# A hybrid encoder block: input projections that start with the landing of x, turns of two chunks at a time, and queries from unsplit operands

### What is the reference?

```python
def rms_norm(x, gain):
    xf = x.astype(jnp.float32)
    y = xf * lax.rsqrt(jnp.mean(xf * xf, axis=-1, keepdims=True) + NORM_EPS)
    return (y * gain.astype(jnp.float32)).astype(x.dtype)
...
    u = rms_norm(h, norm_mix)
    proj = u @ w_in
    dn_qkv, dn_z, dn_b, dn_a, at_q, at_k, at_v, gate_dn, gate_at = split_cols(proj, IN_SPLITS)

    qkv = jax.nn.silu(centred_depthwise_conv(dn_qkv, dn_conv_w))
    dq, dk_, dv_ = split_cols(qkv, (DN_QK_HEADS * DN_DK, DN_QK_HEADS * DN_DK, DN_V_HEADS * DN_DV))
    dq = jnp.repeat(l2_norm(dq.reshape(bsz, n, DN_QK_HEADS, DN_DK)), rep, axis=2)
    dk_ = jnp.repeat(l2_norm(dk_.reshape(bsz, n, DN_QK_HEADS, DN_DK)), rep, axis=2)
```

### Which lines change?

`phase_head` goes away, and its work moves to the front of `phase_wide`. TensorE multiplies x times gain, split into high and low, as soon as each x tile is there: the products of the first two weight tiles go along with the landing of x, the second two steps behind the first. The sum of squares is made beside them, and the root multiplies the results of the projections, on VectorE, instead of x. That scaled result goes into a buffer in SBUF, from which the taps now read, so the PSUM banks come free before the taps. A turn handles eight chunks in four transposes, two chunks to a transpose (three pieces for a tile, where it was seven pieces of three transposes), is stored by two transfers, and stands about one weight tile later. The query tiles are one product over 176 columns with unsplit float32 operands, from places loaded ahead, in place of three float32r products. The parts of the softplus series are spread over several tiles. x lands in four rotating places that use the buffer of the keys. The diff, cut to its core:

```diff
--- before.py
+++ after.py
...
+TURNS, TURN_PAIRS, TURNED = 3, 4, CH + HALF_P
+def pairs_of(c):
+    return [(n, n + 1 < NCH) for n in range(2 * TURN_PAIRS * c, min(2 * TURN_PAIRS * (c + 1), NCH), 2)]
 
 
...
@@ -422,15 +331,15 @@
     for t, (kind, j) in enumerate(TILES_A):
         if kind == "k":
             for c in range(3):
-                put(KT * (t + 2) + 1 + c, "ones", t, c)
-            for c in range(SLOTS):
-                put(KT * (t + 2) + 6 + c, "turn", t, c)
+                put(KT * (t + 2) + 2 + c, "ones", t, c)
+            for c in range(TURNS):
+                put(KT * (t + 3) + 2 * c, "turn", t, c)
         elif kind == "v":
-            for c in range(SLOTS):
-                put(KT * (t + 1) + 7 + c, "turn", t, c)
+            for c in range(TURNS):
+                put(KT * {QKH + VH - 1: Q_AT - QKH + 1, QKH + VH: Q_AT}.get(t, t + 2) + 1 + 2 * c, "turn", t, c)
     for c in range(2):
-        put(KT + 2 + c, "ab", 0, c)
-    put(2 * KT + 6, "sums", 0, 0)
+        put(2 * KT + 5 + c, "ab", 0, c)
+    put(6 * KT + 5, "sums", 0, 0)
     for c in range(2):
         put(KT * Q_AT + 6 + c, "qones", 0, c)
     for i, n in enumerate(ORDER):
...
+XS, LAG = 4, 2
...
+    def query_place(q):
+        return (ring.stage[:, 1, :], r[:, 0:D_MODEL], ring.stage[:, 0, :], sq[:, 0:D_MODEL])[q]
...
+        rstd, acc = sb(nc, ctx, "wd_rstd", [P, WIDE]), sb(nc, ctx, "wd_acc", [P, WIDE])
+        acc_of = lambda sl, shift=0: acc[:, sl * WIN + PAD + shift:sl * WIN + PAD + shift + LEN]
...
+        x_in = [kT[:, i, 0:WIDE] for i in range(XS)]
...
+                for k in range(KT):
+                    if k >= XS:
+                        e.wait_ge(S.hd_squared, k - XS + 1)
+                        e.wait_ge(S.hd_low, k - XS + 1)
+                        e.wait_ge(S.hd_own, k - XS + 1)
+                    e.dma_start(x_in[k % XS], io["x"][k]).then_inc(x_landed[k % XS], 16)
+                    if k == 0:
+                        e.dma_start(ct["gains"][:, :], io["gains"]).then_inc(S.hd_gains, 16)
+                    if k in (0, 2):
+                        ring.load(e, k // 2)
...
-                        for i in range(PER):
-                            at = (PER * c + i) * CH
-                            ins = e.transpose(bank[0:CH, i * P:(i + 1) * P], src[:, at:at + CH], ct["ident"][:, :])
+                        for i, (first, both) in enumerate(pairs_of(c)):
+                            out = bank[:, i * P:(i + 1) * P]
+                            if both:
+                                ins = e.transpose(out[0:TURNED, :], src[:, first * CH:first * CH + TURNED], ct["ident"][:, :])
+                            else:
+                                ins = e.transpose(out[0:CH, :], src[:, first * CH:(first + 1) * CH], ct["ident"][:, :])
...
+                def product(t, k, w_parts):
+                    if is_query(t):
+                        ins = e.matmul(q_bank(t)[:, 0:WIN], w_parts[:, k, :], u_own[:, k, :], start=(k == 0), stop=(k == KT - 1))
+                        if k == KT - 1:
+                            ins.then_inc(S.wd_q_used, 1)
+                        return
+                    wh, wl = w_parts
                     m = wh.shape[2]
-                    if t >= 2:
-                        acc_taken(e, t - 2)
+                    for n, (w, xs) in enumerate(((wh, u[0]), (wh, u[1]), (wl, u[0]))):
+                        for b in range(3):
+                            ins = e.matmul(acc_bank(t, b)[0:m, 0:SPAN], w[:, k, :], xs[:, k, b * SPAN:(b + 1) * SPAN], start=(k == 0 and n == 0), stop=(k == KT - 1 and n == 2))
+                    if k == KT - 1:
+                        ins.then_inc(ring.used, 1)
+                def sums_of_squares(b):
+                    cols = slice(b * BANK, min((b + 1) * BANK, WIDE))
+                    return e.matmul(last_sums if b == 2 else core.ps[6 + b], ct["ones"][:, :], acc[:, cols], start=True, stop=True)
+                e.wait_ge(S.hd_eps, 1)
+                first = weights(0)
+                for step in range(KT + LAG):
+                    if step < KT:
+                        e.wait_ge(S.hd_high, step + 1)
+                        e.wait_ge(S.hd_low, step + 1)
+                        product(0, step, first)
+                    if step == LAG:
+                        second = weights(1)
+                    if step >= LAG:
+                        product(1, step - LAG, second)
+                    if step == KT + LAG - 2:
+                        e.wait_ge(S.hd_added, KT - 1)
+                        acc_taken(e, 0)
+                        sums_of_squares(2)
+                        sums_of_squares(0)
+                        sums_of_squares(1).then_inc(S.hd_summed, 1)
+                e.wait_ge(S.hd_const, ALL_CONST)
+                for t in range(2, NA):
+                    own = weights(t)
+                    acc_empty(e, t)
+                    if t == Q_AT - QKH:
+                        e.wait_ge(S.hd_own_done, 1)
+                    if t == 2:
+                        e.wait_ge(S.hd_logged, 1)
                     for k in range(KT):
-                        for n, (w, xs) in enumerate(((wh, u[0]), (wh, u[1]), (wl, u[0]))):
-                            for b in range(1 if kind_of(t) == "q" else 3):
-                                c1 = WIN if kind_of(t) == "q" else SPAN
-                                ins = e.matmul(acc_bank(t, b)[0:m, 0:c1], w[:, k, :], xs[:, k, b * SPAN:b * SPAN + c1], start=(k == 0 and n == 0), stop=(k == KT - 1 and n == 2))
-                        if k == KT - 1:
-                            ins.then_inc(ring.used, 1)
+                        product(t, k, own)
...
+                def log(cols, sums):
+                    e.activation(rstd[:, cols], sums, ACT.Ln, bias=ct["eps"][:, 0:1], scale=1.0 / D_MODEL).then_inc(S.hd_logged, 1)
+                e.wait_ge(S.hd_gains, 16)
+                for k in range(KT):
+                    e.wait_ge(x_landed[k % XS], 16 * (k // XS) + 16)
+                    e.activation(u[0][:, k, :], x_in[k % XS], ACT.Copy, scale=ct["gains"][:, G_MIX + k:G_MIX + k + 1]).then_inc(S.hd_high, 1)
+                    if k >= 2:
+                        e.wait_ge(S.hd_added, max(1, k - 2))
+                    e.activation(s[k % 2][:, 0:WIDE], x_in[k % XS], ACT.Square).then_inc(S.hd_squared, 1)
+                    if k in (0, 2):
+                        ring.high(e, k // 2)
+                e.wait_ge(S.hd_added, KT - 1)
+                front(0)
+                ring.high(e, 2)
+                e.wait_ge(S.hd_summed, 1)
+                log(slice(2 * BANK, WIDE), last_sums)
+                log(slice(0, 2 * BANK), core.psum[:, 6 * BANK:8 * BANK])
+                e.wait_ge(S.hd_logged, 2)
+                e.activation(rstd[:, :], rstd[:, :], ACT.Exp, scale=-0.5).then_inc(S.hd_rooted, 1)
...
+                def scaled(t):
+                    kind, j = TILES_A[t]
+                    if is_query(t):
+                        return
+                    product_done(e, t)
+                    if is_conv(t):
+                        after(e, S.wd_tapped, convs.index(t))
+                    if is_conv(t):
+                        ins = e.tensor_tensor(by_span(acc[:, :]), acc_all(t), by_span(rstd[:, :]), ALU.mult)
+                    else:
+                        ins = e.tensor_tensor(by_bank((ak if kind == "ak" else av)[:, j, :]), acc_tokens(t), tokens(by_span(rstd[:, :])), ALU.mult)
+                    ins.then_inc(acc_free[t % 2], 1)
...
+                def taps(t, between):
                     e.wait_ge(S.wd_centred, convs.index(t) + 1)
                     shifts = [o for o in range(-PAD, PAD + 1) if o]
                     for o in shifts:
+                        if o == 1 and between:
+                            scores(between.pop(0))
                         for sl in range(1 if kind_of(t) == "q" else GROUPS):
                             own = y[:, sl * LEN:(sl + 1) * LEN]
-                            ins = e.scalar_tensor_tensor(own, acc_slot(t, sl, o), ct["taps"][:, conv_no(t), sl, PAD + o:PAD + o + 1], own, ALU.mult, ALU.add)
+                            ins = e.scalar_tensor_tensor(own, acc_slot(t, sl, o) if is_query(t) else acc_of(sl, o), ct["taps"][:, conv_no(t), sl, PAD + o:PAD + o + 1], own, ALU.mult, ALU.add)
                         if o != shifts[-1]:
                             tap_steps.then(ins)
-                    ins.then_inc(acc_free[t % 2], 1)
+                    ins.then_inc(S.wd_tapped, 1)
...
+                e.memset(ct["eps"][:, :], EPS)
+                e.memset(ct["ones"][:, :], 1.0).then_inc(S.hd_eps, 1)
+                e.wait_ge(S.hd_gains, 16)
+                for k in range(KT):
+                    e.wait_ge(x_landed[k % XS], 16 * (k // XS) + 16)
+                    e.wait_ge(S.hd_high, k + 1)
```

(140 more changed lines are left out.)

118 lines of the change are left out of this document (76 added, 42 removed).

### Where does the old version spend its time?

One profiled execution on the slowest core, in us unless ns is written; L12 is line 12 of the kernel. 1 busy time (PEld: TensorE's weight loads), 2 busy tenths in 40 slices (PEclk: granted clock), 3 DMA queues, 4 the chain that ended last, 5 costly groups with the idle time before them and its releaser, 6 DMA issues. The chain is left out here.

```text
span 954.3 us, 14402 instructions; the slowest of 8 cores (927.0 to 954.3 us)
## 1 busy us (share of the span) xinstructions
PE 845.9 (89%) x5663; PEld 754.4 (79%) x5663; DVE 425.5 (45%) x815; ACT 338.2 (35%) x542; POOL 261.3 (27%) x246
## 2 busy tenths in 40 slices
PE   4069899989986999769999997798999999999998
PEld 2049789778876877658688876687899999999998
DVE  4817675464464232176598950554453211110003
ACT  3423778644554422543443342232102031110003
POOL 0531000213240343100899920486820000000000
PEclk9579999999997999877888889799999999999999
DMA  8011132343334323997622236397414766777771
GB/s 248 6 31 37 31 90 60 85 83 75 79 97 112 103 74 92 233 248 244 176 74 67 67 115 128 77 202 163 113 29 131 223 221 212 227 225 224 224 231 55
DMA packets 82006, 124.35 MB, mean 130 GB/s; under 512 B 34390, under 2 KB 54825, under 8 KB 81563
## 3 DMA queue, kind: packets, MB, share of 16 engines
q1 hardware_dynamic: 72259, 94.67, 36.9%
q10 hardware_dynamic: 9680, 28.76, 11.3%
HBM read 105.68 MB, written 15.97 MB: 127 GB/s over the span
## 5 line engine op out<-in xcount | busy, mean ns | idle before, releaser
L638 PE MATMUL psum<-u_hi,wa_hi 128*128 128x352 f32 (+2 forms) x440 | 111.9, 355 | 35.7 <-PEq L324 32.1
L799 DVE SCALAR_TENSOR_TENSOR w_shared<-psum,ct_taps,w_shared 128x171 f32<-128x171 f32 x304 | 98.1, 389 | 45.0 <-ACT w_shared L658 43.2
L638 PEld LDWEIGHTS psum<-u_hi,wa_hi 128*128 128x128 f32 (+1 forms) x440 | 72.3, 189 | 57.6 <-issue 47.6
L638 PE MATMUL psum<-u_hi,wa_lo 128*128 128x352 f32 (+2 forms) x440 | 99.0, 326 | 0.0
L638 PE MATMUL psum<-u_lo,wa_hi 128*128 128x352 f32 (+2 forms) x440 | 98.8, 325 | 0.0
L920 POOL TENSOR_TENSOR wd_system<-wd_decay,ct_strict 57x456 f32<-57x456 f32 x21 | 23.4, 1113 | 216.3 <-ACT wd_decay L699 147.0
L638 PEld LDWEIGHTS psum<-u_lo,wa_hi 128*128 128x128 f32 (+1 forms) x440 | 76.0, 189 | 1.7
L638 PEld LDWEIGHTS psum<-u_hi,wa_lo 128*128 128x128 f32 (+1 forms) x440 | 76.0, 188 | 1.7
L687 ACT ACTIVATE wd_tk<-psum 57x384 f32<-57x384 f32 x84 | 39.6, 480 | 61.7 <-PE psum L597 45.9
L959 POOL TENSOR_TENSOR sv_rest<-sv_rest,sv_work 120x210 f32<-120x210 f32 (+43 forms) x56 | 48.8, 871 | 4.4
L959 DVE TENSOR_TENSOR sv_mats<-sv_mats,sv_work 128x55 f32<-128x55 f32 (+27 forms) x55 | 48.5, 881 | 1.9
(11 more groups left out here) (275 smaller groups left out, 1617.4 us busy)
## 6 DMA issues: line engine op xcount, KB each, us to landing
w_shared<-in_weights SPq DMA_DIRECT2D x65, 512.0 KB, 4.6
w_stage<-in_weights SPq DMA_DIRECT2D x29, 512.0 KB, 4.6
w_stage<-in_weights ACTq DMA_DIRECT2D x24, 512.0 KB, 4.1
w_shared<-in_weights ACTq DMA_DIRECT2D x17, 512.0 KB, 4.1
wb_tiles<-in_weights SPq DMA_DIRECT2D x14, 512.0 KB, 4.9
dn_v<-wd_tk SPq DMA_DIRECT2D x56, 96.0 KB, 2.7
dl_v<-dn_v SPq DMA_DIRECT2D x21, 256.0 KB, 5.6
dl_k<-dn_k ACTq DMA_DIRECT2D x34, 128.0 KB, 3.6
```

The costliest lines, as they stand in the source:

```text
L638: ins = e.matmul(acc_bank(t, b)[0:m, 0:c1], w[:, k, :], xs[:, k, b * SPAN:b * SPAN + c1], start=(k == 0 and n == 0), stop=(k == KT - 1 and ...
L799: ins = e.scalar_tensor_tensor(own, acc_slot(t, sl, o), ct["taps"][:, conv_no(t), sl, PAD + o:PAD + o + 1], own, ALU.mult, ALU.add)
```

### How long did it take before?

| | before |
|---|---|
| median of 2 runs | 953.19 us (947.61 to 958.77) |
| the profiled execution, its own time | 956.09 us |
| its span, slowest core (core 5) | 954.3 us (cores 927.0 to 954.3) |
| TensorE busy | 845.9 us, 89% |
| VectorE busy | 425.5 us, 45% |
| ScalarE busy | 338.2 us, 35% |
| GpSimd busy | 261.3 us, 27% |

### Faster or slower?

The edit saved 5.2% of the run time.

The changed kernel takes 905.32 us (median of 11 runs, 900.65 to 909.72), the kernel before 952.98 us (10 runs). The ratio of the times is 0.9484, 95% interval 0.9454 to 0.9515: 5.2% faster, 47.7 us less. In some executions one die is granted a lower clock and the time is some per cent longer (here one of 965.85 us, left out); ratios and their intervals go by the others alone. The profiled execution took 905.04 us; its slowest core, core 3, has a span of 903.2 us (cores 879.6 to 903.2).

A forecast was written before the change was run, and what follows sets the result against it. TensorE was taken as the bound: idle until all of x is normalised and split, then nearly full. 45 + 14 + 6 + 8 - 8 = 65 us turned 953 into 888, put at 885 us, range 864 to 910.

The forecast's parts named there:

- the head: Start of the projections: TensorE follows the landing of x, third weight tile near 37 us instead of 82; saves 45 us.
- Turns: Transposes between projection products: 84 turns costing 32 us become 132 transposes in 36 pieces, about 18 us; saves 14 us.
- Queries: Query tiles: 96 products 0.11 us apart become 32 unsplit ones at 0.145 us each; saves 6 us.
- The 8 us of idle time: Before the queries, piled-up turns leave TensorE idle for 8.2 of 20 us; later places should return about 8.
- Against it: Projection tiles: one more VectorE pass of about 1.2 us per tile and a longer chain; takes off 8 us.
- The feared case: Twelve key and value tiles: VectorE's chain paces them at 21 us, not 18, clock lower; about 950 us, within 2% 0.05.

### Why was the prediction right in direction and size, and where it missed?

The forecast was 885 us, from 864 to 910; the kernel takes 905.3, inside the range, 20 us above the likeliest time.

**The main cause of the 47.7 us.** It is the head. The third weight tile starts 44.1 us earlier on core 0 (39.3 instead of 83.4 us). The forecast of 45 us held, and so did its mechanism: TensorE starts once the first x tile is split and then follows the splitting. Only the pace was put too slow. VectorE sets it with two passes, 2.5 us for each x tile (on the slowest core its last splits start at 22.15, 24.62 and 27.09 us), where about 3 us were forecast; all eight tiles took 22 us, from 6.3 to 28.5 us, where 24 to 28 were. A run that let TensorE start only when all of x was split took 918.4 us, 13 us more than the change by the medians and 18 by the ratios to the kernel before. So much comes from multiplying while x lands; the other part, that x is no longer normalised and split in a chain behind the root, is read from the starts in the traces, not from a run of its own.

**Turns: forecast 14 us, right as work.** A turn is a group of transposes that TensorE puts between products. In the kernel before a turn of three transposes held back full products by 0.34 us in all, so 84 of them cost 29 us, where the forecast had 32. After, 24 turns of four at 0.44 and 12 of three at 0.34 us come to 15, where it had 18. That is 14 us saved in TensorE's work, an estimate from the traces; no run undid the turns alone.

**Queries: forecast 6 us, right as work.** On core 0 sixteen unsplit products took 2.38 us up to the next one, 0.15 us each: 32 x 0.15 = 5 us instead of 96 x 0.11 = 11. The 8 us of idle time that the later places of the turns were to give back didn't come: TensorE waits 12.0 us in one piece for ScalarE there, which itself waits for the taps of the last value tile. The stretch of the query tiles became 3.5 us shorter on core 0, not 14.

**Against it: forecast 8 us, the step that failed.** Head, turns and queries together saved 44 + 14 + 6 = 64 us, by the figures above, and the kernel gained 48. So 16 us were lost again, to waits, where the prediction had 8 us of new costs and 8 us of idle time given back, nothing in sum. It counted one more VectorE pass for each tile and a longer chain. It overlooked what the new buffer does to the taps themselves: with both tensor operands in SBUF, twelve taps take 8.42 us beside GpSimd and 3.89 without, a mean of 474 ns over all taps instead of 389. It also looked past SyncE: the stores of the chunk systems stand behind those of the turns, so GpSimd gets its buffer back late, 72.7 us of waits in all, and then works just where the taps are. These waits were there before the change as well, 69.2 us.

Issuing these stores first, and nothing else, brought the changed kernel to 885.7 us, 19.6 us less by the medians and 14 by the ratios, and so to 0.9334 of the kernel before, or 63 us less. Reading the taps from PSUM, and nothing else, brought it to 889.5 us (0.9373), 16 or 10 us less. Both together took 886.5 us (0.9329), so the gains don't add, and either edit is nearly enough. The traces say why for most of it: the last value tile's 24 taps took 11.98 us beside GpSimd, 7.75 us when they read PSUM, and 7.84 us when GpSimd had its buffer back early and was done before them; TensorE's wait behind them went from 12.0 to 7.7 and 7.8 us. Its waits for ScalarE's exponential of the decay, behind GpSimd, came to 7.1 us; 2.0 us were left with the taps from PSUM, and none with the stores first. The same order of stores in the kernel before was worth 3.6 us. What the prediction missed is thus an old order of stores that cost little as long as the taps read PSUM, and 14 to 20 us once they read SBUF. The later place of the turns and their two transfers may add to it; that wasn't taken apart.

The feared case, that VectorE's chain sets the pace of all value and key tiles at 21 us each and the clock falls, was seen in part. On core 0 the last five value tiles took 94.6 us, 18.9 each, instead of 18.0 before, and the six tiles ahead of them 16.4 each instead of 17.1; on the slowest core two value tiles took 21.5 us each. The clock didn't fall: its mean over the span is 0.941 on the slowest core, 0.926 before. The mean of 0.74 that the fear was built on isn't that of a dense TensorE. In the kernel before it is the stretch of the query tiles, in which TensorE idles: from 290 to 295 us it was busy for 1.42 of 5 us at a clock of 0.50, the lower level, and at 1.00 again from 300 us on.

The Trainium skill, "SBUF — State Buffer", section "Who interferes with whom", states that a VectorE instruction with two SBUF inputs contends with a GpSimd instruction that reads SBUF, and that one with a single SBUF input, outside certain faster modes, doesn't. The runs agree on both sides: a mean of 474 ns with the product in SBUF, 387 ns with it in PSUM, in otherwise nearly the same kernel.

### What carries over to other kernels?

When a change moves an operand from PSUM to SBUF to free a bank, price the VectorE instructions that read it beside GpSimd, not alone, and ask what GpSimd's late work will meet. Look at the queue that issues the stores as at an engine: a store put behind others that aren't ready yet holds back whoever needs its buffer, and such a wait can cost 4 us in one version and 14 to 20 in the next. If two suspects may sit on one chain, run each alone and both together, since the sum of the single gains (here 36 us by the medians, 25 by the ratios) may be nearly twice what there is to win (19 or 15 us). Run the kernel that you compare with again beside them: here the kernel before moved by 5 us between two series of runs.

### What did the runs show of the hardware?

GpSimd lost little in the clash. Its six operations on 57x456 elements took 6.62 us from 236.41 us of the kernel after, beside the slow taps, and 6.22 us from 228.75 us of the kernel before, beside taps that read PSUM. Twelve taps went from 3.89 to more than 8 us (8.42 us from 176.94 us). VectorE bore nearly all of the cost there. It isn't always so: beside VectorE's split of a weight tile (214.03 us of the kernel before, both operands in SBUF, 1.24 us long) one GpSimd operation took 1.93 us instead of 0.94.

A busy TensorE isn't granted its full clock throughout. Several cores spend a stretch of 60 to 120 us at a steady 0.81, which lies between the two levels of 1.2 and 2.4 GHz: from 440 to 560 us on core 5 of the kernel before, from 400 to 520 us on core 3 of the changed one, and from 260 to 320 us on core 4 with the stores of the systems issued first, where the attention tiles took 89.6 us instead of 80. Being busy isn't enough for it: from 750 to 800 us core 3 of the changed kernel was busy for all 50 us at 1.00. Whoever compares stretches of two kernels has to see first whether one of them lies at 0.81. This is why the starts above were read on core 0, whose stretch at 0.81 begins, in both kernels, only behind the parts compared.
